# Decoder trunk on one core: VectorE's work of the token mixer spread anew over the input projection

**Profile.** One profiled execution on the slowest core, in us unless ns is written; L12 is line 12 of the kernel. 1 busy time (PEld: TensorE's weight loads), 2 busy tenths in 40 slices (PEclk: granted clock), 3 DMA queues, 4 the chain that ended last, 5 costly groups with the idle time before them and its releaser, 6 DMA issues.

```text
span 1679.1 us, 22303 instructions
## 1 busy us (share of the span) xinstructions
PE 1558.0 (93%) x8892; PEld 1228.6 (73%) x8892; DVE 1182.2 (70%) x1384; ACT 820.3 (49%) x954; POOL 58.1 (3%) x49
## 2 busy tenths in 40 slices
PE   6999988988999999998999889789999999999993
PEld 4767856766888888885678557478888888888882
DVE  4677885486666665545568854568888888888884
ACT  2354226424222222124542264457777777777765
POOL 6300000000000000000000000020000000000001
PEclk9799988798999999999999888899999999999996
DMA  8352220063555555431111101669999999999964
GB/s 329 101 208 94 89 101 1 33 243 99 177 180 183 182 181 179 143 142 50 64 52 52 51 1 38 221 226 400 391 381 390 391 394 392 382 385 397 392 253 163
DMA packets 93575, 341.37 MB, mean 203 GB/s; under 512 B 9888, under 2 KB 13984, under 8 KB 90784
## 3 DMA queue, kind: packets, MB, share of 16 engines
q1 hardware_dynamic: 91168, 331.56, 54.5%
q0 software_dynamic: 2304, 8.39, 1.4%
HBM read 317.89 MB, written 22.02 MB: 202 GB/s over the span
## 4 chain that ended last, share of the span: by engine, by line
PE 86%; DVE 6%; ACT 4%; issue 2%; DMA 1%; SPq 0%; POOL 0%; DVEq 0%; ACTq 0%; POOLq 0%
PE ps L609 36%; PE ps L1132 10%; PE ps L1130 10%; PE ps L1131 10%; DVE scr L1595 3%; PE ps L573 1%; PE ps L937 1%; PE ps L580 1%; PE ps L911 1%; PE ps L587 1%; DVE scr L1592 1%; PE ps L764 1%; PE ps L756 1%; PE ps L622 1%; DMA cst<-in_consts 1%
## 5 line engine op out<-in xcount | busy, mean ns | idle before, releaser
L609 PE MATMUL ps<-hhi,whi 128*128 128x512 f32 x720 | 299.8, 416 | 2.4 <-ACT sg L1456 2.4
L1592 DVE TENSOR_TENSOR wlm<-rawm,hlo 128x2048 fp32r<-128x2048 f32 x120 | 274.8, 2290 | 36.3 <-ACT hlo L1229 34.6
L1173 ACT ACTIVATE whi<-raw 128x1024 fp32r<-128x1024 f32 (+1 forms) x114 | 125.6, 1104 | 348.3 <-PE ps L609 327.7
L609 PE MATMUL ps<-hhi,wlo 128*128 128x512 f32 x720 | 285.9, 397 | 0.0
L609 PE MATMUL ps<-hlo,whi 128*128 128x512 f32 x720 | 285.0, 396 | 0.0
L1229 ACT ACTIVATE hlo<-rawm 128x2048 fp32r<-128x2048 f32 x120 | 230.0, 1917 | 79.3 <-PE ps L1132 75.4
L1602 DVE TENSOR_TENSOR wlo<-raw,whi 128x1024 fp32r<-128x1024 f32 (+1 forms) x114 | 147.3, 1293 | 151.1 <-ACT whi L1173 149.2
L1131 PE MATMUL ps<-wlm,xgh 128*128 128x512 f32 x480 | 187.7, 391 | 0.0
L609 PEld LDWEIGHTS ps<-hhi,whi 128*128 128x128 f32 x720 | 136.6, 190 | 47.1 <-issue 14.3
L609 PEld LDWEIGHTS ps<-hhi,wlo 128*128 128x128 f32 x720 | 136.4, 189 | 34.4
L609 PEld LDWEIGHTS ps<-hlo,whi 128*128 128x128 f32 x720 | 136.7, 190 | 31.7 <-issue 2.6
(11 more groups left out here) (316 smaller groups left out, 2447.3 us busy)
## 6 DMA issues: line engine op xcount, KB each, us to landing
rawm<-in_wm SPq DMA_DIRECT2D x360, 512.0 KB, 7.3
raw<-in_w SPq DMA_DIRECT2D x98, 512.0 KB, 3.6
adah<-in_ada SPq DMA_DIRECT2D x56, 512.0 KB, 4.4
scr<-in_ada SPq DMA_DIRECT2D x20, 1024.0 KB, 6.7
raw<-in_w SPq DMA_DIRECT2D x16, 704.0 KB, 4.1
xs<-scr SPq DMA_DIRECT2D x15, 512.0 KB, 5.4
ys<-yb SPq DMA_DIRECT2D x15, 512.0 KB, 8.8
xg<-xs SPq DMA_DIRECT2D x14, 512.0 KB, 7.0
```

Of the source, the lines that this page charges most:

```text
L609: ins = pe.matmul(ps[:, b, :], a, r[:, k0 + k, :], start=(start and first and k == ks[0] and n == 0), stop=(stop and last and k == ks[-1] ...
L1173: act.activation(whi[:, slot, 0:width], raw[:, slot, 0:width], ACT.Copy).then_inc(sem("hi_ready"), 1)
L1592: return dve.tensor_tensor(out, a, b, op)
```

**Starting point.**

| what | value |
|---|---|
| median of 3 runs | 1676.28 us (1675.68 to 1681.04) |
| profiled execution, its own time | 1681.04 us |
| span in the profile | 1679.1 us |
| granted TensorE clock, mean | 0.948 |
| busy, TensorE / VectorE / ScalarE | 1558.0 / 1182.2 / 820.3 us |
| chain that ended last, TensorE / VectorE / ScalarE | 86% / 6% / 4% |
| TensorE's L756 (inverse_x) waiting for VectorE's transpose L1780 | 1.9 us in 2 waits |

**Task.**

```python
def token_mixer(h, cos, sin, w_in, sinks, dn_conv_w, ..., w_out):
    proj = h @ w_in
    aq, ak, av, dq, dk, dv, db, da, dz, cv = jnp.split(proj, idx, axis=-1)
    q, k = partial_rope(aq, cos, sin), partial_rope(ak, cos, sin)
    y_attn = swa_attention(q, k, v, sinks)                 # window 128, sinks
    qkv = jax.nn.silu(causal_dwconv(concat([dq, dk, dv]), dn_conv_w))
    ...
    o = gated_delta_rule(qd, kd, vd, g, beta)
    ...
    ca, cb = jnp.split(cv, 2, axis=-1)
    u = ca * jax.nn.sigmoid(cb)
    u = causal_dwconv(u, cv_dw_w) + cv_dw_b                # 31 taps, 256 channels
    y_cv = jax.nn.silu(layernorm(u, cv_ln_g, cv_ln_b))
    return jnp.concatenate([y_attn, y_dn, y_cv], axis=-1) @ w_out

def gated_delta_rule(q, k, v, g, beta):                    # chunks of 64 tokens
    ...
    L = jnp.where(strict, einsum(kbeta, kc) * decay, 0.0)
    T = triangular_solve(eye + L, eye)
    u = einsum(T, vc * beta)
    w = einsum(T, kbeta * exp(gc))
    a_intra = einsum(qc, kc) * decay
    def step(state, inp):                                  # 8 chunks in turn
        v_new = u_i - w_i @ state
        o = q_i @ state + a_i @ v_new
        state = state * gl + k_i.T @ v_new
```

**Modification.** The taps are dealt out otherwise: none in level 1, three in each later level, four or six in each t from 10, with both channel halves strictly in turn instead of the first half leading by six. Over t up to 14 this makes 32 taps instead of 40, up to the end of the loop 48 instead of 51. TensorE's rotations move from after the tiles 12 to 16 into their middles, and VectorE's ropes from the start of t = 13 to 17 to after the low part of t = 12 to 16. The subtraction `queries_less_absorbed` stands at the end of t = 14. The updates `state` stand before and after the low part of t = 16 and 17. VectorE copies the upper half of UW and the whole of VTOK, ScalarE the lower half of UW; the product `absorb` waits for both halves.

```diff
--- before.py
+++ after.py
@@ -776,7 +776,8 @@
 
                 def absorb():
 
-                    pe.wait_ge(sem("uw_ready"), v)
+                    pe.wait_ge(sem("uw_low"), v)
+                    pe.wait_ge(sem("uw_high"), v)
                     for hd, m, cp, u, cr, pr in units():
                         at = hd // 2 * 8 + 4 * cp + m
                         ins = pe.matmul(ps[64 * (hd % 2):64 * (hd % 2) + 64, 2 + at // 4, at % 4 * 128:at % 4 * 128 + 128],
@@ -872,9 +873,9 @@
                 middle[9].append(lambda: values_in_tokens(1))
                 middle[11].append(values_turned)
                 for c in range(5):
-                    after.setdefault(12 + c, []).append(lambda c=c: rotate((4, 0, 1, 2, 3)[c]))
-                middle[16] = [lambda: scan_step(0)]
-                after[16].insert(0, lambda: scan_step(1))
+                    middle.setdefault(12 + c, []).append(lambda c=c: rotate((4, 0, 1, 2, 3)[c]))
+                middle[16].append(lambda: scan_step(0))
+                after[16] = [lambda: scan_step(1)]
                 middle[17] = [lambda: scan_step(2)]
                 after[17] = [lambda: scan_step(3)]
 
@@ -1299,13 +1300,7 @@
                 def solved():
 
                     act.wait_ge(sem("uw_done"), v)
-                    act.activation(UW, four_banks(), ACT.Copy).then_inc(sem("uw_ready"), 1)
-
-                def values_by_token():
-
-                    act.wait_ge(sem("vt_done"), v)
-                    act.activation(VTOK, ps[:, 6, :].rearrange("p (n d) -> p n d", n=4), ACT.Copy)\
-                        .then_inc(sem("vtok_ready"), 1)
+                    act.activation(UW[:, 0:8, :], four_banks()[:, 0:8, :], ACT.Copy).then_inc(sem("uw_low"), 1)
 
                 def absorbed():
 
@@ -1353,8 +1348,6 @@
                     if t >= I_CB and not I_CA <= t < I_V:
                         act.wait_ge(sem("tile_done"), T_IN[layer] + t + 1)
                         copied(t)
-                    if t == 11:
-                        values_by_token()
                     if t == 6:
                         decays(1, EA)
                     if t == 7:
@@ -1773,7 +1766,8 @@
                     if lv < 5:
                         dve.wait_ge(sem("x_done"), 5 * layer + lv)
                         mark(tt(cmp(MT), cmp(EL), lev(lv + 1)), "mt_ready")
-                    taps((6, 4, 4, 4, 3)[lv - 1])
+                    if lv > 1:
+                        taps(3)
                     dve.wait_ge(sem("yt_done"), 5 * layer + lv)
                     if lv < 5:
                         link(tt(cmp(TT), cmp(TT), two(4), ALU.subtract))
@@ -1798,10 +1792,7 @@
                     link(tt(q, q, cosb[:]))
                     mark(tt(q, q, ROTT, ALU.add), "roped")
 
-                lead = 6
-                tap_list = [(d, 0) for d in range(lead)]
-                for d in range(CV_K):
-                    tap_list += [(d, 1)] + ([(d + lead, 0)] if d + lead < CV_K else [])
+                tap_list = [(d, n) for d in range(CV_K) for n in range(2)]
 
                 def taps(m):
 
@@ -1827,6 +1818,11 @@
                             ins = stt(ST[:, n, hp, :], ST[:, n - 1, hp, :], egl[:, hp * 8 + n:hp * 8 + n + 1], new[:, hp, :])
                         mark(ins, "state_ready")
 
+                def solved():
+
+                    dve.wait_ge(sem("uw_done"), v)
+                    dve.tensor_copy(UW[:, 8:16, :], four_banks()[:, 8:16, :]).then_inc(sem("uw_high"), 1)
+
                 def queries_less_absorbed():
 
                     dve.wait_ge(sem("wk_done"), v)
@@ -1841,16 +1837,18 @@
                     if t == 7:
                         query_scaled(0)
                         query_scaled(1)
-                    if t >= 13:
-                        roped((4, 0, 1, 2, 3)[t - 13])
+                    if t >= 16:
+                        state(2 * (t - 16))
                     if t < 6:
                         short_conv(t)
+                    if t == 12:
+                        dve.wait_ge(sem("vt_done"), v)
+                        dve.tensor_copy(VTOK, ps[:, 6, :].rearrange("p (n d) -> p n d", n=4)).then_inc(sem("vtok_ready"), 1)
                     if I_INV <= t < I_INV + 5:
                         level(t - I_INV + 1)
                     if t == 6:
                         keys_scaled()
-                    if t < 16:
-                        split(T_IN[layer] + t + 2)
+                    split(T_IN[layer] + t + 2)
                     if t == 1:
                         rows_begin()
                     if t == 3:
@@ -1863,27 +1861,25 @@
                         dve.wait_ge(sem("sincos"), 2)
                         link(dve.tensor_scalar(cosb[:], cosb[:], C("rotm"), C("nrotm"), ALU.mult, ALU.add))
                         link(dve.tensor_scalar(sinb[:], sinb[:], C("rotm"), None, ALU.mult))
+                    if 12 <= t < 17:
+                        roped((4, 0, 1, 2, 3)[t - 12])
+                    if t >= 16:
+                        state(2 * (t - 16) + 1)
                     if layer == 0 and t == 5:
                         ada_groups((G_IN,))
                         ada_groups((G_IN + 1,))
                     if layer == 0 and t in (6, 9):
                         ada_groups((G_IN + (2 if t == 6 else 3),))
-                    if 10 <= t < 15:
-                        taps((3, 3, 3, 4, 6)[t - 10])
-                    if t == 15:
+                    if t >= 10:
+                        taps(3 if t == 13 else 4 if t != 15 else 6)
+                    if t == 13:
+                        solved()
+                        taps(1)
+                    if t == 14:
+                        queries_less_absorbed()
                         taps(2)
-                        queries_less_absorbed()
-                        taps(3)
-                    if t == 16:
-                        state(0)
-                        taps(3)
-                        state(1)
-                        split(T_IN[layer] + 18)
                     if t == 17:
-                        state(2)
-                        taps(3)
-                        split(T_IN[layer] + 19)
-                        state(3)
+                        taps(2)
 
                 def maxima(i):
```

**Effect.** Change in run time: +1.1%.

| | before | changed |
|---|---|---|
| median of 6 runs each | 1679.86 us (1675.68 to 1681.28) | 1698.43 us (1691.55 to 1702.67) |
| profiled execution, its span | 1679.1 us | 1701.4 us |
| granted TensorE clock, mean | 0.948 | 0.940 |
| Gram product to channel mean, first layer | 113.8 us | 124.6 us |
| Gram product to channel mean, second layer | 111.7 us | 123.0 us |

The changed kernel is slower: ratio 1.0112, 95% interval 1.0094 to 1.0131, 18.6 us between the medians. The last two rows are distances in the chain of waits, from the Gram product (L724, behind tile 7) to the mean over channels of the convolution (L956, L957 after the change). They grew by 10.8 and 11.3 us, 22.2 together, and the two spans differ by 22.3 us: all of it was lost in this stage, about equally in both layers.

A forecast was written before the change was run, and what follows sets the result against it. TensorE was taken as the limit until about tile 15 of each input projection, VectorE after it. About 5.8 us a layer, 11.5 in both, less 1.9 us back made 9.5 us slower: 1685.8 us, between 1678 and 1692.

The forecast's parts named there:

- convolution taps left for the stretch behind low part 17: Input projection, VectorE: 30 taps instead of 22 left once low part 17 starts, eight more costing 5.4 us.
- The step that failed: Input projection, TensorE: four rotations instead of three ahead of the end of tile 15, one more of 1.06 us.
- copies of VTOK and of half of UW: UW halves counted as no term, since the copy has slack until the absorb product; VTOK's copy not mentioned.
- TensorE's wait for the transpose: Level 1, whose taps go: TensorE's wait for the transpose comes back, 1.9 us in all.
- VectorE's longer waits for the high parts of tiles 18 and 19: Late input projection: new places of rope and state updates make VectorE wait more, estimated at 1 us per layer.
- credit of 1.28 us for the earlier query subtraction: VectorE: the subtraction of absorbed queries moves ahead of the start of low part 17, saving 1.28 us there.
- The strongest way to the other side: Input projection: earlier ropes and shorter levels fill both engines' gaps, 3 us less per layer, 1670 us; chance of faster 0.10.

**Why the prediction was wrong: right in direction, half in size.**

**The direction was right, in good part for another reason.** The prediction said slower, by 9.5 us, lost in the input projection of both layers. The loss was 18.6 us (1698.43 against 1679.86 us), all of it between the Gram product behind tile 7 and the mean over channels of the convolution (10.8 and 11.3 us more in the profiled executions). But the forecast rested on convolution taps left for the stretch behind low part 17 (VectorE's low part of the last tile of the input projection's weights), 10.8 us of its sum, and those are worth 3 to 7 us. The larger part of the loss, 13.2 us, came from a step that the sum had at 2.1. In the first layer half of what was lost (5.1 of 10.8 us) was lost ahead of low part 17, where the sum had 1.06.

**The step that failed: a moved rotation was priced by its own length.** The sum had 1.06 us per layer for one rotation more ahead of the end of tile 15. It did not ask what the rotation waits for. A rotation is a product of TensorE, and it writes a PSUM bank that VectorE must have read out first: for the first rotation by the copy of VTOK (the values by token), which is new on VectorE, for each other one by the rope before. Behind a finished tile that had been done, and no rotation waited. In the middle of the tiles 12, 13 and 16 it had not, and TensorE, which takes its products in the order of its program, stood still, with the half tile that it could have done standing behind. In the changed kernel it waited at rotations 2.5, 1.0 and 1.8 us in the first layer (2.2, 1.0 and 1.8 in the second). After the first and last of them its granted clock was down: the half tile behind took 4.34 us where one behind a rotation takes 2.80 at full speed, and 4.56 us where one behind a scan step takes 3.01. Those are 2.5 + 1.0 + 1.8 + 1.5 + 1.6 = 8.4 us in the first layer, and 8.1 in the second, in place of 1.06.

This is the main cause of the measured outcome. With the rotations alone put back behind their tiles, the changed kernel took 1684.85 us, 5.4 above the kernel before instead of 18.6. The stage from the Gram product to the channel mean became 8.2 and 7.8 us shorter, close to the sum just made; that comparison is of two profiled executions, which differ by 17.3 us, while 13.2 us went by the medians. The 1.06 us is there too, but it only moved: it came ahead of low part 17, which starts 6.0 us earlier with the rotations put back (2.5 + 1.0 + 1.5 + 1.06 = 6.1), and it was missing behind it, where 2.3 us went (1.8 + 1.6 - 1.06). With the taps dealt as before on both sides the moved rotations make 16.0 us (1679.15 us without them, 1.5 below the kernel before; 1693.99 with them, 14.5 above it). The kernel before with only the rotations moved took 1715.74 us, 35.1 more, as there the ropes come later still.

The order of matmuls can be read in the trace: at 179.7 us TensorE had the second half of tile 12 before it, with its weights in place, and did nothing of it until the rotation had run at 182.25 us. The Trainium skill, page "TensorE: Matmul & The Clock Gate", section "Step-by-step: what each phase is for", says that weight loads may be pulled ahead but matmuls stay in program order; the trace agrees with it, with 2.50 us of idle time.

The lower clock can be read too: in the 5.5 us from 182.2 us on, the granted clock averages 0.69, and matmuls of 512 columns start 0.42 us apart, later again 0.23, the two levels of 1.2 and 2.4 GHz. The same page of the Trainium skill, in "Wait — 56ns, not 53.3ns?", states 426.7 and 215.7 ns for these; the trace agrees for the first, and its full-speed spacing is 0.23 us, some 8% above the second.

**A copy that moved to another engine moved behind that engine's work.** The prediction gave the copies of VTOK and of half of UW (the solved u and w) no term. For UW that was right: the product `absorb` waited in neither kernel. For VTOK it was wrong: the copy takes VectorE 0.68 us, but four taps, 2.71 us together, stood ahead of it, and the first rotation waits for it. With the VTOK copy back on ScalarE the loss was 12.4 us instead of 18.6.

**The taps were miscounted, and priced too high.** The prediction had eight more taps behind low part 17 (30 instead of 22). They are six: the two taps that close t = 14 stand as an unchanged line in the diff and were overlooked; the changed kernel has 34 up to t = 14, 50 up to the end of the loop and 28 behind, and the text on the change ahead of the prediction has the same mistake. And it charged them nearly in full, 5.4 us per layer. In the kernel before, VectorE was idle some 4 us of this stretch, and part of the taps went in there: with the new taps alone the kernel before took 1682.55 us, 3.1 more than before in both layers together, not told apart from no change by its interval (0.9997 to 1.0025). Putting the taps back won 4.1 us in the changed kernel (1693.99 us), part of it at the rotations, where the first wait became 0.67 us shorter. Once the rotations were back too it won 6.8 us (5.4 above before, to 1.5 below it; some 5 us by the stage lengths). That is 3 to 7 us in all, where the prediction had 10 to 11.

**The rest was near nothing, as the sum had it in part.** 1.9 us were to come back from TensorE's wait for the transpose, and 0.7 us did (1.9 to 1.2). The estimate of 1 us per layer for VectorE's longer waits for the high parts of tiles 18 and 19 was low and yet no cost of its own: in the first layer they were 1.6 us before, 5.4 in the changed kernel and 3.1 with rotations and taps both put back, where the kernel took no longer than before. The credit of 1.28 us for the earlier query subtraction is real in VectorE's list, but it is small beside the rest: with rotations and taps both put back, everything else stays new and the time is 1679.15 against 1680.64 us (0.9982 to 1.0016).

**The strongest way to the other side did not come.** It was that earlier ropes and rotations let the two engines fill each other's gaps, 1670 us. VectorE's idle time between the marks grew instead: of the 36.7 us behind tile 15 it was busy 29.9, where it had been busy 26.9 of 31. The new gaps, 3.24 and 2.20 us, are waits for high parts of tiles, which wait for TensorE, which waits for ropes.

**The range**, up to 1692 us, was too narrow because the new places of five products on the engine that sets the pace were read as a change of 1 us, with no allowance for what those products wait for. The forecast was counted from 1676.28 us, 3.6 below the later median of the kernel before; counted from there, 18.6 us more is 1694.9, also outside.

Three things stay open. How much of the 3 to 7 us for the taps depends on what else is changed can't be told, as the intervals of these runs are 4 to 11 us wide. How much of the loss is the lower clock is not certain either: behind equal waits it was down in one layer and up in the other. And what rotations in the middle would do with ropes placed to be ready for them was not tried.

**What to carry to other kernels.**

When a product is moved to an earlier place in the list of the engine that sets the pace, price it by what it waits for at its new place, not by its length: look up in the timeline when its inputs and its bank are ready, and count the wait, the matmuls behind it, and what the other engine then waits for. Small products with late inputs belong behind the work that needs nothing of them. A copy that is moved to a free-looking engine lands behind what that engine's list has at that place, and whoever waits for it pays for that too.

More work put behind a point costs only what does not fit into the idle time that is already there: six taps of 0.66 us per layer, 8 us of work in both, cost 3 us when they were the only change, and the interval of that run holds none.

**What the runs showed of the hardware that was not expected.**

TensorE's clock came down behind short waits, but not each time. In the changed kernel, behind the waits of 2.50 and 2.17 us at tile 12 and behind that of 1.82 us at tile 16 in both layers, the next eight or nine matmuls of 512 columns started 0.42 us apart, and the half tile took 4.34 to 4.56 us instead of 2.80 or 3.01. So the wait of 2.50 us cost 4.0 us there, and that of 1.82 us cost 3.4.

The same wait at tile 16 went otherwise elsewhere. With the copy of VTOK back on ScalarE the half tile behind it took 3.01 us in the first layer (wait 1.81 us, granted clock 1.00) and 4.56 us in the second (1.82 us, 0.72). With the taps dealt as before it took 3.01 and 3.58 us, and waits of 1.83 and 1.50 us at tile 12 left the engine at full speed. In the kernel before with the new taps alone, whose longest waits there are 1.46 and 1.42 us, a half tile took 4.14 us in the second layer and 2.79 in the first. Behind 1.00 us at tile 13 the clock stayed up in each of these traces. The length of the last wait does not settle it; what else TensorE had done in the time before differs, and it was not separated.
